# Second input projection begun during the first tile's routing, in a hybrid decoder step on one core

### What does this kernel compute?

```
h  = rmsnorm(x, norm1_g);  z = h @ w_in               # (rows, 2048) @ (2048, 6200)
ya = gated short conv(z);  yb = NSA attention(z);  yc = mLSTM(z)
x  = x + concat(ya, yb, yc) @ w_out                   # (2048, 2048)
h  = rmsnorm(x, norm2_g)
q  = h @ peer_wq                                      # (2048, 2048): 8 heads x 2 halves x 128
s  = q . subkeys;  s1, s2 = top-16 of each half       # 128 keys a half
e  = top-16 of the 256 sums s1 + s2                   # 128 experts of 16384 for every row
x  = x + sum_e softmax(e) * gelu(h . u[e]) * v[e]     # u, v: (16384, 2048), gathered by row
y  = rmsnorm(x, final_norm_g)
```

### What was edited?

Five things move. The ring's loads of `w_in` for tile 1 wait only for their slot, and no longer for the end of the routing. The loads of x for tile 1 and the samples stand among the query weights, before part 8. The row norms of tile 1 and the samples are taken one pair earlier on ScalarE and VectorE. The transposed x is written by ScalarE, 32 scaled copies after its scaling of x, instead of by VectorE after the routing. TensorE waits for the last scores only before it transposes the sample rows.

```diff
@@ SyncE
-                    if t:
-                        sp.wait_ge(v_acc0, 1)
-                    sp.dma_start(X[r], x_rows[t]).then_inc(ld_x, 16)
-                    if t:
-                        sp.dma_start(XS[rows(2)], x_rows[2]).then_inc(ld_xs, 16)
-                        sp.wait_ge(v_cd, 1)
-                    else:
+                    if t == 0:
+                        sp.dma_start(X, x_rows[0]).then_inc(ld_x, 16)
...
-                            if i:
+                            if t or i:
                                 sp.wait_ge(w_used, W0[t] + i * NSLOT + s - 3)
...
                     for n in range(12 if w is w_out else 0, 16):
+                        if t == 0 and w is peer_wq and n == 8:
+                            sp.wait_ge(v_acc0, 1)
+                            sp.dma_start(X, x_rows[1]).then_inc(ld_x, 16)
+                            sp.dma_start(XS[rows(2)], x_rows[2]).then_inc(ld_xs, 16)
@@ TensorE
-                if t:
-                    pe.wait_ge(a_sc, 4 * t)
                 if t < 2:
                     pe.wait_ge(a_xn, t + 1)
                     transposed(t, X, t_x)
                     if t:
                         pe.wait_ge(a_xn, 3)
+                        pe.wait_ge(a_sc, 4)
                         transposed(2, XS, t_x, 4)
-                    pe.wait_ge(v_xt, (4, 12)[t])
+                        pe.wait_ge(a_xt, 32)
+                    else:
+                        pe.wait_ge(v_xt, 4)
@@ ScalarE
-                    if t == 0 and c == 2:
+                    if t == 0 and c == 1:
                         first_square(1)
                         first_square(2)
-                if t == 0:
-                    first_root(1)
-                    first_root(2)
+                    if t == 0 and c == 2:
+                        first_root(1)
+                        first_root(2)
...
                     first_scale(1)
                     first_scale(2)
+                    for u, xt, bank in ((1, XT, 0), (2, XTS, 4)):
+                        n = ROWS[u]
+                        for k in range(KT):
+                            if k % 4 == 0:
+                                act.wait_ge(t_x, 4 * u + k // 4 + 1)
+                            nc.scalar.activation(xt[:, k, 0:n], ps[:, bank + k // 4, (k % 4) * P:(k % 4) * P + n], ACT.Copy, scale=G1T[:, k:k + 1]).then_inc(a_xt, 1)
@@ VectorE
-                for u, xt, bank in ([(0, XT, 0)], [(1, XT, 0), (2, XTS, 4)], [])[t]:
+                for j in range(4 if t == 0 else 0):
...
-                    if t == 0 and c == 1:
+                    if t == 0 and c == 0:
                         first_mean(1)
                         first_mean(2)
-                    if t == 0 and c == 2:
+                    if t == 0 and c == 1:
                         first_rstd(1)
                         first_rstd(2)
```

More of the change, by code:

```diff
@@ L294, in hybrid_step @@
         v_own, a_own, a_xn = sem("vector_step_done"), sem("x_ss_or_root"), sem("x_scaled")
-        v_rstd1, t_x, v_xt = sem("rstd1_ready"), sem("x_transposed"), sem("xt_stored")
+        v_rstd1, t_x, v_xt, a_xt = sem("rstd1_ready"), sem("x_transposed"), sem("xt_stored"), sem("second_xt_stored")
         w_slot = [sem("w_slot%d_in" % s) for s in range(NSLOT)]
@@ L802, in _ @@
                 else:
+                    pe.wait_ge(a_sc, 4 * t)
                     pe.wait_ge(ld_z, 16)
@@ L1438, in _ @@
                     dve.wait_ge(ld_small, 48)
-                for u, xt, bank in ([(0, XT, 0)], [(1, XT, 0), (2, XTS, 4)], [])[t]:
[L1440 to L1444, removed]
+                for j in range(4 if t == 0 else 0):
+                    dve.wait_ge(t_x, j + 1)
+                    nc.vector.tensor_tensor(XT[:, 4 * j:4 * j + 4], ps[:, j].rearrange("p (q n) -> p q n", q=4),
+                                            bc(G1T[:, 4 * j:4 * j + 4].unsqueeze(2), [P, 4, P]), ALU.mult).then_inc(v_xt, 1)
                 paced_at = [0]
```

### What did one profiled run look like?

The page is one execution under the profiler, slowest core; times in us unless marked ns, Lnnn a source line. Parts: engine busy times, 40 slices in busy tenths (PEclk is TensorE's granted clock), DMA queues, the critical chain, the costliest instruction groups (busy, mean ns, idle before and its releaser), DMA issues.

```text
span 2808.6 us, 19789 instructions
## 1 busy us (share of the span) xinstructions
PE 1603.8 (57%) x6033; PEld 910.3 (32%) x6033; DVE 1950.1 (69%) x2704; ACT 276.1 (10%) x592; POOL 1101.7 (39%) x644
## 2 busy tenths in 40 slices
PE   7996858688999664986676776355495000000000
PEld 3453652223444334755555555111132000000000
DVE  0223187664787565587787778786656999999998
ACT  1021110000121101111121211000110000000000
POOL 0000003222455132133343434123304878888885
PEclk9998988899999777998888888667698555555555
DMA  8776759997999889999999998879989999999997
GB/s 280 254 223 208 256 175 403 414 411 276 353 407 389 304 330 376 320 377 390 393 407 382 408 402 348 279 287 343 376 321 368 422 420 403 422 422 422 422 422 298
DMA packets 263189, 990.94 MB, mean 353 GB/s; under 512 B 31153, under 2 KB 56438, under 8 KB 179272
## 3 DMA queue, kind: packets, MB, share of 16 engines
q0 software_dynamic: 92160, 671.13, 58.8%
q1 hardware_dynamic: 169912, 317.30, 32.4%
q10 hardware_dynamic: 1040, 1.59, 0.2%
HBM read 978.63 MB, written 19.77 MB: 355 GB/s over the span
## 4 chain that ended last, share of the span: by engine, by line
PE 38%; DMA 23%; POOL 16%; DVE 11%; issue 5%; SPq 5%; ACT 1%; DVEq 0%; POOLq 0%; ACTq 0%
POOL arena L1865 16%; PE ps L787 15%; DMA arena<-in_peer_v_dram,arena 8%; DMA arena<-in_cache_nsa_kv_dram 5%; DMA arena<-in_w_in_dram 5%; PE ps L855 4%; PE ps L1014 3%; PE ps L390 3%; DVE arena L1306 3%; PE ps L747 2%; SPq L594 2%; PE ps L393 2%; SPq L595 2%; DMA arena<-in_peer_u_dram,arena 2%; DMA arena<-in_peer_wq_dram 1%
## 5 line engine op out<-in xcount | busy, mean ns | idle before, releaser
L1865 POOL DMA_INDIRECT arena<-in_peer_u_dram,arena x320 | 507.2, 1585 | 1095.1 <-DVE arena L1303 636.0
L1303 DVE CUSTOM_DVE_ANT_0 arena<-arena 128x2048 bf16<-128x2048 f32 x320 | 733.4, 2292 | 186.9 <-DMA arena<-in_peer_u_dram,arena 171.3
L1865 POOL DMA_INDIRECT arena<-in_peer_v_dram,arena x320 | 594.3, 1857 | 581.7 <-DVE arena L1306 201.8
L1306 DVE SCALAR_TENSOR_TENSOR arena<-arena 128x2048 f32<-128x2048 f32 x260 | 611.4, 2351 | 88.7 <-DMA arena<-in_peer_v_dram,arena 52.0
L787 PE MATMUL ps<-arena 128*128 128x512 f32 (+3 forms) x1248 | 554.0, 598 | 62.2 <-DMA arena<-in_w_in_dram 42.5
L787 PEld LDWEIGHTS ps<-arena 128*128 128x128 f32 (+1 forms) x1248 | 210.6, 184 | 376.3 <-issue 352.5
L855 PE MATMUL ps<-arena 128*128 128x512 f32 (+1 forms) x384 | 197.7, 673 | 36.9 <-DMA arena<-in_w_out_dram 36.6
L747 PE MATMUL ps<-arena 128*128 128x512 f32 x288 | 140.4, 639 | 49.5 <-DMA arena<-in_peer_v_dram,arena 47.7
L390 PE MATMUL ps<-arena 128*128 128x128 f32 x512 | 76.0, 323 | 88.7 <-DMA arena<-in_cache_nsa_kv_dram 88.7
L855 PEld LDWEIGHTS ps<-arena 128*128 128x128 f32 (+1 forms) x384 | 74.0, 198 | 147.1 <-issue 145.8
L1014 PEld LDWEIGHTS ps<-arena 128*128 128x128 f32 x1024 | 118.0, 195 | 4.2 <-issue 4.2
(11 more groups left out here) (337 smaller groups left out, 1610.8 us busy)
## 6 DMA issues: line engine op xcount, KB each, us to landing
arena<-in_w_in_dram SPq DMA_DIRECT2D x96, 1024.0 KB, 5.6
arena<-in_w_out_dram SPq DMA_DIRECT2D x48, 1024.0 KB, 7.5
arena<-in_peer_wq_dram SPq DMA_DIRECT2D x48, 1024.0 KB, 6.6
arena<-in_cache_nsa_kv_dram SPq DMA_DIRECT2D x128, 384.0 KB
arena<-in_cache_nsa_kv_dram SPq DMA_DIRECT2D x128, 128.0 KB
arena<-in_state_win_kv_dram SPq DMA_DIRECT2D x32, 256.0 KB, 21.5
out_s_win_dram<-in_state_win_kv_dram SPq DMA_DIRECT2D x1, 8064.0 KB
arena<-in_peer_u_dram,arena POOLq DMA_INDIRECT x320, 10.3
```

The lines of the kernel that those rows point to most:

```text
L1303: nc.vector.tensor_tensor_reduce(out=PROD, in0=rows_in, in1=H[t], scale=1.0, scalar=0.0, op0=ALU.mult, op1=ALU.add, accum_out=DOTS[:, c:c ...
L1306: nc.vector.scalar_tensor_tensor(out=ACC[t], in0=rows_in, scalar=GG[:, t, c:c + 1], in1=ACC[t], op0=ALU.mult, op1=ALU.add).then_inc(g_used, 1)
L1865: nc.gpsimd.indirect_dma_start(BUF[SLOT[p]], None, tables[kind], bass.IndirectOffsetOnAxis(EIDX[:, t, c:c + 1].bitcast(U32), 0)).then_inc( ...
```

### How long did it take before?

| what | us |
|---|---|
| median of 3 runs | 2806.63 (2804.26 to 2808.48) |
| profiled execution, its span | 2808.6 |
| TensorE busy, VectorE busy | 1603.8, 1950.1 |
| first index set of tile 0 reaches GpSimd | 371.4 |
| VectorE marks the end of tile 0's routing (`v_cd`), first `w_in` part of tile 1 issued | 419.19, 419.51 |
| ScalarE's scaling of x of tile 1 and of the sample tile, one each | 2.0 |
| TensorE's 16 transposes of x of one prompt tile | 3.7 |
| ScalarE's 16 stores of transposed h of tile 0, together | 4.2 |
| VectorE's 8 stores of transposed x (tile 1 and sample) | 3.8 |

### What was predicted before the run?

The prediction took tile 1's projection, about 426 to 674 us, to be bound by DMA shared between weights and gathers. Its terms, 18 plus 15, gave 33 us, hence 2774 us, range 2760 to 2790.

### What happened to the run time?

New time over old: 0.9947, so faster.

The changed kernel took 2795.19 us, the median of 16 runs; the kernel before took 2807.98 us in 16 runs beside it. The ratio is 0.9947, with a 95% interval of 0.9934 to 0.996, which is 11 to 19 us: about 15 us faster (the two medians stand 12.8 us apart), less than half of the 33 us that were forecast, and outside the stated range. The profiled execution spans 2797.3 us.

The account below looks back on a forecast made before the run.

Parts of the forecast that it names:

- The start: Tile 1's projection: products start at about 402 us instead of 425.9, 24 us earlier, as the change fills the routing gap.
- The first term: Tile 1's projection: seven weight parts, 7.3 MB, no longer compete with gathers, 18 us less at 414 GB/s.
- The second term: End of tile 1's projection: TensorE ends almost with the gathers, returning perhaps 15 us of VectorE's 33.4 us wait.
- The way to the other side: Tile 1: gathers use up the weight lead before 645 us, first routing some 4 us late: 2811 us; slower 0.04.

### Why the prediction had the direction right and the size wrong

**The start was right.** The prediction put tile 1's first product at 402 us, and it came at 400.0, against 425.9 before. Its 7.2 us for a part is not what its row gives (three parts in 23.2 us are 7.7 us each), but unhindered parts took 7.2 to 7.6 us, so little hangs on it. VectorE, without its 3.8 us of stores, began its gathered rows 4.8 us earlier (421.0 against 425.8 us).

**The first term was too large.** Of the 33 us of the sum, 18 were for bytes: it counted seven weight parts, 7.3 MB, as moved ahead of the gathers, worth 18 us at 414 GB/s. The bytes moved from 300 to 426 us grew from 26.4 to 31.0 MB, by 4.6 MB: the old kernel had moved 1.9 MB from 390 to 426 us too, and this was not subtracted, and most of the seventh part came after 426 us (its queue moved 0.26 MB from 421 to 426 us). At 414 GB/s, 4.6 MB are 11 us. VectorE's 64 rows ended 10.9 us earlier (627.2 against 638.1 us), but this does not confirm the term: 4.8 us of it are their earlier start, and a stop of the rows that fell away accounts for the rest. With nothing changed in the old kernel but that its rows no longer wait for TensorE, they ended 5.9 us earlier (632.2 us).

**The second term failed.** It said that TensorE, with seven parts of lead, would end almost together with the gathers, and that this would give back 15 us of the 33.4 us for which VectorE waits for the transposed queries. (By its own first term the gathers would have ended at some 620 us and TensorE at 635 to 640, so "almost together" still meant a wait of 15 to 20 us.) The wait is still 28.7 us, so 4.7 us came back. Together 10.9 + 4.7 = 15.6 us, which is by how much VectorE's first copy of the transposed queries, the end of the stage, came earlier (15.5 us) and about what the whole kernel gained (0.9947, about 15 us).

**The main cause of the outcome: the change both moves weights ahead and removes the stop that used to let weights catch up.** VectorE's rows are paced by TensorE's progress: step i, of two or three rows, waits until i - 2 parts are used. In the old kernel TensorE fell behind at about 558 us; VectorE stopped (7.2 us for TensorE, then 3.4 us more), the gathers stopped with it (GpSimd waited 8.5 us for a free buffer), and five parts ran back to back from 570 to 606 us. With the change TensorE was 37 us ahead (9th and 14th part), so the pace never held VectorE. A gathered row came every 3.2 us to the end, and TensorE got one weight part per 11.9 us where it needs 7.2. From 426 to 627 us, when the rows end after the change, the weights' queue moved 17.86 MB against 21.01 before: 3.15 of the 4.6 MB of lead were lost. Of the 37 us, 15.5 were left at the 25th part.

**Both halves were measured.** With the pace taken from the old kernel, so that its rows run unchecked as in the new one, it became slower by 0.41% (1.0027 to 1.0056), about 11.5 us. From there the change is worth 1.0041 - 0.9947 = 0.94%, some 26 us; 25 us of it show in the stage from VectorE's first routing step to its first copy of tile 1's transposed queries (324.8 against 299.9 us). The prediction overlooked that the old kernel already had part of that by its stop. With the pace of the changed kernel tightened by four parts, so that the rows wait for TensorE, the stage became 30.7 us shorter than before, and the kernel took 0.9915 (0.9894 to 0.9937). That 30.7 us lie near the 33 us forecast is chance: it is another kernel, and neither term of the sum came out. But it shows that the lead was real, and that the unchecked gathers took the rest of it.

**What in the change gives the gain.** With the weights held back to the end of the routing and x still prepared early by ScalarE, the kernel took 0.9989 (0.9973 to 1.0005): x alone and the freed VectorE give 3 us or nothing. With four parts loaded early but products held back it took 0.9973, about half of the gain. By difference the rest comes from products during the routing, each of which frees a ring slot for another load while the engines are idle.

**Later stages kept most of it.** Tile 1's row norm came 16.3 us earlier (1055.3 against 1071.6 us), and the profiled executions end 11.3 us apart. With the tighter pace 31 us of stage became about 24 us of time (0.85% of 2808 us; 18 to 30 us by the interval). Where that difference goes is not settled; the interval nearly holds it.

**The way to the other side was half right.** The prediction's strongest case for a slower kernel (2811 us) had the gathers take the engines whenever they are asked for, the lead used up, and the first routing held up by some 4 us. More than half of the lead went like that, not all, and x among the query weights did not delay the first routing (356.0 against 355.7 us).

### What carries over to other kernels?

When two streams share full DMA engines, count for an engine's earlier start only the net bytes that it moves ahead, with those that the old kernel moved in the gap subtracted. What they are worth depends on what the other stream then does: the same 4.6 MB are 11 us at the full rate, and here the change gave about 15 us with the old pace in both kernels, some 26 us against an old kernel whose gathers ran unchecked too, and some 19 us with the tight pace in both. Look for a throttle that the old lateness set off: a lead that switches it off gives back what the throttle had given, so a change that creates slack wants the pace set anew. And before holding an engine back in an experiment, read what else stands behind it in its order of work.

### What did the runs show of the hardware?

The split between the streams was unexpected. While both had work queued after the change, a gathered row of 1,024 KB came every 3.24 us and a weight part of 1,024 KB every 11.9 us, 3.7 to 1, though freed ring slots were asked for at once (median 38 us from issue to landing, from 426 to 627 us). The queues after the change from 500 to 600 us, when neither stream stopped (packets, MB, share of 16 engines), gathers first:

```profile
q0 software_dynamic: 4429, 32.26, 78.2%
q1 hardware_dynamic: 4429, 8.81, 23.0%
```

Both queues moved the same number of packets, and the bytes divide as the packets' sizes, 7.3 KB for gathers and 2.0 KB for weights, 3.7 to 1. With the weights held back to the end of the routing the counts were as even, 3,990 and 3,993 from 430 to 520 us. The Trainium skill, "DMA: Bandwidth & Descriptors", section "Queues, rings and completion order", says that each DMA engine alternates between the queues that have work, packet by packet. The measured counts agree with that rule. No run here changed the packet size, so that larger weight packets would win a larger share is not shown.
